# State-space scan tables built once in the first stage and kept in DRAM, with side work beside the projections re-timed

**Profiler page.** How to read it: one execution, slowest core, us unless ns; L and a number is a source line. 1 busy time by engine, 2 the same in 40 slices (tenths; PEclk the granted TensorE clock), 3 DMA queues, 4 the chain that set the end, 5 groups by cost and what they waited for, 6 DMA issues and landing times.

```text
span 2749.5 us, 38237 instructions; the slowest of 8 cores (2727.9 to 2749.5 us)
## 1 busy us (share of the span) xinstructions
PE 2227.5 (81%) x14360; PEld 1236.2 (45%) x14360; DVE 962.0 (35%) x1633; ACT 542.6 (20%) x933; POOL 345.2 (13%) x288
## 2 busy tenths in 40 slices
PE   0467745567766686776999999999999999999998
PEld 0234423334434343443566544554465456445543
DVE  1534158765556752422332224211111211121133
ACT  1224012222211124532321112210011001001111
POOL 0130042244323400000000000000000000000000
PEclk9788967788888898798999999999999999999999
DMA  8134851122122226156565352432443344334342
GB/s 181 49 111 152 143 117 38 34 50 45 42 44 59 52 39 137 32 102 121 100 138 142 66 108 51 85 65 47 81 74 62 62 77 77 61 62 77 62 108 92
DMA packets 54243, 223.05 MB, mean 81 GB/s; under 512 B 8224, under 2 KB 22816, under 8 KB 32160
## 3 DMA queue, kind: packets, MB, share of 16 engines
q0 software_dynamic: 23616, 153.66, 31.3%
q1 hardware_dynamic: 30448, 66.95, 7.5%
HBM read 353.69 MB, written 21.59 MB: 136 GB/s over the span
## 4 chain that ended last, share of the span: by engine, by line
PE 65%; DVE 16%; DMA 8%; ACT 5%; issue 4%; SPq 2%; DVEq 1%; ACTq 0%; POOL 0%; POOLq 0%
PE ps L654 61%; DVE arena L1267 10%; ACT arena L994 2%; DVE arena L1404 2%; SPq L354 2%; DMA arena<-cv 1%; ACT L994 1%; DMA arena<-xp 1%; DVE arena L1279 1%; DVE arena L1275 1%; DMA arena<-xm 1%; PE ps L741 1%; ACT arena L997 1%; DMA arena<-p_v 1%; DMA arena<-vb_d 1%
## 5 line engine op out<-in xcount | busy, mean ns | idle before, releaser
L654 PE MATMUL ps<-arena 128*128 128x432 bf16 (+3 forms) x11376 | 2061.4, 343 | 132.3 <-ACT arena L997 49.4
L654 PEld LDWEIGHTS ps<-arena 128*128 128x128 bf16 x11376 | 1108.7, 99 | 1057.2 <-issue 200.3
L1267 DVE TENSOR_TENSOR arena<-arena 128x432 bf16<-128x432 bf16 (+8 forms) x728 | 342.4, 470 | 553.9 <-ACT arena L994 483.2
L1267 DVE TENSOR_TENSOR arena<-arena,ps 128x512 f32<-128x512 f32 (+4 forms) x340 | 207.3, 610 | 838.1 <-PE ps L654 741.1
L513 POOL TENSOR_TENSOR arena<-arena 128x1152 f32<-128x1152 f32 (+2 forms) x112 | 251.1, 2242 | 314.2 <-ACT arena L994 181.5
L994 ACT ACTIVATE arena<-ps 128x432 bf16<-128x432 f32 (+1 forms) x192 | 94.1, 490 | 784.9 <-PE ps L654 784.9
L994 ACT ACTIVATE arena<-ps,arena 128x432 f32<-128x432 f32 (+4 forms) x240 | 130.5, 558 | 504.6 <-PE ps L654 476.0
L994 ACT ACTIVATE arena<-arena 128x1 f32<-128x1 f32 (+5 forms) x127 | 127.4, 1013 | 445.4 <-DVE arena L1267 209.7
L502 POOL DMA_DIRECT2D arena<-p_w x64 | 33.8, 529 | 981.4 <-PE ps L654 842.0
L741 PE MATMUL ps<-arena 128*128 128x288 bf16 (+2 forms) x136 | 31.8, 386 | 123.0 <-DVE arena L1473 123.0
L1279 DVE SCALAR_TENSOR_TENSOR arena<-arena 128x2048 bf16<-128x2048 f32 (+3 forms) x53 | 120.5, 2274 | 23.1 <-ACT arena L994 11.2
(11 more groups left out here) (72 smaller groups left out, 420.5 us busy)
## 6 DMA issues: line engine op xcount, KB each, us to landing
arena<-p_w POOLq DMA_DIRECT2D x64, 1024.0 KB, 8.3
arena<-p_gate POOLq DMA_DIRECT2D x24, 1024.0 KB, 10.4
arena<-xm SPq DMA_DIRECT2D x18, 1024.0 KB, 11.6
y<-arena SPq DMA_DIRECT2D x9, 1024.0 KB, 3.8
arena<-xp SPq DMA_DIRECT2D x8, 1024.0 KB, 6.0
arena<-ck POOLq DMA_DIRECT2D x16, 512.0 KB, 13.2
arena<-cv POOLq DMA_DIRECT2D x16, 512.0 KB, 16.9
arena<-p_wo POOLq DMA_DIRECT2D x8, 1024.0 KB, 22.3
```

Of the source, the lines that this page charges most:

```text
L654: inst = E.matmul(bank(b)[:, 0:n], lhs(kc), rhs(kc), start=kc == 0, stop=kc == KC - 1)
L1267: E.tensor_tensor(out, a, b, op).then_inc(s_dve, did('dve', *name))
```

**Timings so far.**

| | us |
|---|---|
| median of 3 runs | 2768.55 |
| the three runs | 2748.98, 2768.55, 3063.81 |
| the profiled execution, its own time | 2751.07 |
| its span on the slowest core | 2749.5 |
| spans of the 8 cores | 2727.9 to 2749.5 |
| PE busy | 2227.5 (81%) |
| DVE busy | 962.0 (35%) |
| ACT busy | 542.6 (20%) |
| POOL busy | 345.2 (13%) |

**Computes.**

```python
xn = rmsnorm(x, norm1_g)
z = xn @ w_in                    # columns: pool 1024 | ssm 1024 | q 1024 | 3 gates x 2048
# S5 branch: 64 groups of 16 channels, 64 complex states each
dt = exp(log_dt)[:, None]
mag = exp(dt * ar)
abr, abi = mag * cos(dt * ai), mag * sin(dt * ai)
fr, fi = (xr * ar + xi * ai) / den, (xi * ar - xr * ai) / den     # xr = abr - 1, xi = abi
bu = u @ (f * B)                 # complex
h = associative_scan(a * h_prev + bu)                             # complex, over positions
y = Re(C h) + D * u
zg = gelu(y); zg = zg * sigmoid(zg @ glu_w + glu_b)
# pool branch: windows of 2, 4, 8, 16 rows; attention branch: 4 heads on 256 memory tokens
merged = sum_i sigmoid(gate_i) * branch_i @ proj_i
x = x + merged @ w_out
x = x + relu(rmsnorm(x) @ w1) ** 2 @ w2
```

**Patch.**

- **Tables.** The tables of all 8 chunks (cosine, sine and decay, 3 x 128x512 f32) are made in the u stage: POOL computes the phases (`table`: nine operations on 128x512 and a small memset), ACT takes two sines (`tables`), SP stores them in a new DRAM tensor (`store_tab`, 0.79 MB). In the later stages SP loads one chunk's tables at side step 9 (`load_tab`). The table operations on DVE and the sines on ACT leave the side steps. The panels u1 to u3, k0 and k1 are now issued between POOL's tables.
- **Parameters.** Their loads go first in SP's queue and the computation goes ahead of the first tile on DVE and ACT. It is done on stacked tiles: one sine for four arguments, the powers in three doublings, the factors in one go: some 62 DVE operations where there were about 165.
- **Side steps.** PER = 10. `K` is made at j = 2, `Xp` at 4, `Xm` at 7, `Hprev` at 9, and `y` of a chunk at j = 1 of the next. Beside the pool projection only 20 of the 24 units have a side step. POOL's matrices move to j = 3, 5 and 7.
- **Buffers.** Three `xin`, four buffers of keys, three of values. Values are computed after mc = 2 and 5, not 3 and 7.
- **The start of the pool projection.** ACT and POOL no longer wait for the stores of keys and values; DVE waits for one of them in its first `windows`. The first two `pool_state` loads go out at the start of i = 4, and the copy `pool_old` leaves the start.

Cut to its core:

```diff
-PER = 11
+PER = 10
 # SP: loads, and the tables' way to DRAM and back
             def load_x(i):
-                if i >= 2:
-                    E.wait_ge(s_dve, at('dve', 'nrm', NORM[i - 2]))
+                if i >= 3:
+                    E.wait_ge(s_dve, at('dve', 'nrm', NORM[i - 3]))
+            def store_tab(ch):
+                E.wait_ge(s_act, at('act', 'tab', ch))
+                E.dma_start(out=tab_d[ch], in_=tst[ch % 2].rearrange("p a b c -> p (a b c)")).then_inc(...)
-            for i in range(2, 6):
+            for i in range(3, 6):
                 load_x(i)
+                if i > 3:
+                    store_tab(i - 4)
                     if nx < 19 and (i == 2 or mc % 2 == 1):
                         load_x(nx)
                         nx += 1
+                    if i < 2 and mc % 2 == 1 and i * 4 + mc // 2 < 6:
+                        store_tab(2 + i * 4 + mc // 2)
+                if ch < 7 and j == 9:
+                    E.wait_ge(s_dve, at('dve', 'Hprev', ch))
+                    load_tab(ch + 1)
-            E.wait_ge(sem('o_kv'), 32)
...
 # POOL
+            def table(ch):
+                if ch >= 2:
+                    E.wait_ge(sem('o_tab%d' % (ch % 2)), at('o_tab%d' % (ch % 2), ch - 2))
+                out = tst[ch % 2]
+                tt(tph, bc(phin[:, ch * 4:ch * 4 + 4], 128), bc_mid(ciota, 4), ALU.mult)
+                for q, name in ((1, 'tabi'), (0, 'tabr')):
...
+                    E.tensor_scalar_add(trd, tph, MAGIC).then_inc(s_pool, did('pool'))
+                    E.tensor_scalar_add(trd, trd, -MAGIC).then_inc(s_pool, did('pool'))
+                    tt(out[:, q], tph, trd, ALU.subtract, name, ch)
+            E.wait_ge(s_dve, at('dve', 'phin'))
+            E.wait_ge(s_act, at('act', 'rho8'))
+            E.wait_ge(sem('c_cols'), 16 * 7)
+            for ch in range(8):
+                table(ch)
+                if ch < 5:
+                    put_panel()
             def v_seq(sq):
-                if sq >= 2:
-                    E.wait_ge(s_pe, at('pe', 'so', sq - 2))
+                if sq >= 3:
+                    E.wait_ge(s_pe, at('pe', 'so', sq - 3))
...
 # PE, side steps
+                if j == 1 and 0 < ch <= 8:
+                    ssm_out(ch - 1)
                 if j == 0:
                     ssm_matrices(ch)
-                if j == 3:
+                if j == 2:
+                    ssm_kernel(ch)
+                if j == 4:
                     E.wait_ge(sem('upre'), at('upre', ch))
                     ssm_state(ch, 'Xp', upre, 128, 128)
-                if j == 6:
+                if j == 7:
                     ssm_state(ch, 'Xm', um[ch % 2], CC, CC)
-                if j == 9:
-                    ssm_out(ch)
 # ACT, in the u stage, after copy_T at the odd places
+                        if i < 2 and i * 4 + mc // 2 < 6:
+                            tables(2 + i * 4 + mc // 2)
 # DVE
-                if j == 0 and ch < 8:
-                    tt(tq[0], bc(chunk4(phin, ch), 128), bc_mid(ciota, 4), ALU.mult)
-                    cp(tq[1].bitcast(I32), tq[0])
-                    cp(Ri, tq[1].bitcast(I32))
-                    tt(Ri, tq[0], Ri, ALU.subtract, 'tabi', ch)
...
-                if j == 2:
-                    E.tensor_scalar_add(tq[0], tq[0], 0.25).then_inc(s_dve, did('dve'))
...
```

More of the change, by code:

```diff
@@ L164, in emit @@
         back('C', g0_)
+        mvst = [alloc('C', [512]) for _ in range(2)]
+        back('C', g0_)
         xs2 = alloc('C', [D], BF16)
@@ L201, in emit @@
             SLOT['M%d' % k] = alloc('M', [4096], BF16)
-        xin = [alloc('Q', [D]) for _ in range(2)]
+        xin = [alloc('Q', [D]) for _ in range(2)] + [xin2]
+        mkst = [alloc('Q', [256]) for _ in range(2)]
         back('Q', int(114.375 * KB))
@@ L346, in emit @@
         D3 = (0, 1, 2)
+        beside_pool = {}
+        for i in range(8):
+            for g in range(3):
+                if g > 0 or i % 2 == 1:
+                    beside_pool[(i, g)] = len(beside_pool)
         def side_of(k):
@@ L1035, in act_program @@
                 copy_T(i)
-            parameters()
+                if i % 2 == 1:
+                    tables(i // 2)
             for i in range(5):
@@ L1538, in gated_merge @@
                         beside(mc, gi)
[L1539 to L1540 removed]
+            gated_merge('pool', lambda mc, gi: side(20 + mc * 3 + gi))
+            for k in range(68, 92):
                 side(k)
```

409 lines of the change are left out of this document (220 added, 189 removed).

**Effect.** The edit saved 4.4% of the run time.

The changed kernel is faster: 0.956 of the time of the kernel before, with a 95% interval of 0.945 to 0.966. The median of its runs is 2690 us, but in two of them, 2735 and 2978, one die's clock was lower than the other's; the two left took 2633.5 and 2644.7 us. The profiled execution is the one of 2644.72 us, span 2643.2. Against the span of before, 2749.5, that is 106 us, where the prediction had 166.

A forecast was written before the change was run, and what follows sets the result against it. Up to 1396 us a chain from engine to engine bounds the kernel, then PE; 2751 - 16 (u) - 67 (pool projection) - 53 (pool merge) - 7 (q, GLU) - 23 (attention) = 2585 us, range 2515 to 2665.

The forecast's parts named there:

- Start of `u`: At the front: with fewer DVE parameter operations, `u` starts at 62 us instead of 78.9.
- u stage: Start and u stage: 51 us won ahead, 35 given back in five longer turns; net -16 us.
- rule on table loads: u stage: a drain of 1.38 us per table switch would add 14 us, sum 2599; left out.
- Values: Rest of u, keys and values, before the pool projection: same code, 0 us.
- Pool projection: Its start and stage: 26 from an earlier first window, 22 table operations, 6 and 13 more; -67 us.
- Pool merge: Pool merge: a cycle of 64 us for 10 units, 307 us instead of 360; -53 us.
- q and GLU: q, GLU: no merge products on DVE, 100 us instead of 107; -7 us.
- Attention: Sequences' attention: a third value buffer lets loads out one mc earlier and shortens two waits; -23 us.
- Late `Hprev`: Rival, merge: POOL's matrices fall on both `turn_in`s, 74 us a chunk; 2633, or 2648 with pool projection loss; chance 0.13.
- PE alone: Rival: only PE's work is left, 57 us a chunk in the merge, and more won in u; 2525; chance 0.13.
- throttled u stage: Rival, u stage: POOL's tables at 28 us each hold up u; 2666, with half of it 2625; chance 0.18.
- Slower: Rival, u stage: POOL's table operations of 5 us or more delay the u panels; 2808; chance 0.02.

The follow-up runs named there:

- Experiment 2: The changed kernel with x loads one turn earlier and the tables' arithmetic on DVE instead of POOL: span 2582.6 us.
- experiment 11: Changed kernel with earlier x loads, tables on DVE, earlier `Xm`, keys and values staged in free tiles, values at old places: 0.923 of the kernel before, span 2530.6 us.
- experiment 4: The changed kernel without POOL's scan matrices `V` and `Z` of chunks 1 to 7 (outputs not the layer's): span 2542.5 us, six cycles 330.8.
- experiments 3 and 5: The changed kernel with the state's six products moved from step 6 to step 3 (six cycles 396.2 us), or to step 0 (379.7, span 2610.8).
- experiment 8: The changed kernel with two value buffers instead of three: span 2663.5 us, from `y` of chunk 7 to the end 1750.2.

**Why the prediction was right, and where it missed.**

The kernel is faster by over 2%, and 2644.7 us lies in the range of 2515 to 2665, 60 us above the 2585 forecast; two thirds of the gain came. By the steps:

*Start of `u`*, 62: measured 68.44. The cause is a step that I had not followed: SP's load of tile 5 stands behind the store of table 0, and POOL's first table took 20 us. Experiment 2 starts `u` at 60.2.

*u stage.* The load of tile 6 went out at 79.17 (74 forecast), and from there to the third token range it took 137.8 us, where before's 98.1 (124.89 to 222.95) and the 35 of my sum make 133. Net 10 us less won than forecast, half from each. The turn of 17.8 us was well described as a serial ring, with two table loads of 1.28 in it, though two turns took 23.6 and 26.4. "The third `xin` is worth nothing" is borne out for the ring by the times, not by a run: each load of tiles 6 to 12 went out at least 12 us after the tile two places ahead was scaled, so two buffers would have let it go as early. POOL's table, taken as 12 us, costs 13.1 or more, and is the limit at once when the loads are moved. Of the rule on table loads: at 133.93 the load takes 1.28 us and the sine begins 1.29 after it, so the drain of 1.38 us that the Trainium skill (ScalarE: Activation LUTs, "What ACT_TABLE_LOAD costs") adds isn't there; the trace disagrees with it as before.

*Values*, +5.4 instead of 0: not settled. PE waits 18.3 us for `p_v` here, 15.0 before, but experiment 11 moved the blocks and gained nothing.

*Pool projection.* The first window came 18.9 us earlier counted from the end of values (21.6 against 40.5 us behind it), between my 26 and the 12 that I gave for a store landing 22 us after its issue; it landed after 20. The rest, 41 forecast, brought 35.

*Pool merge*, -53 forecast, -12.6 measured: the step that missed. Some 28 of the 40 us are the cycle's length (4.8 cycles of 69.9 instead of 64); the other 12 I put down to the count, since the stage is four whole cycles and a part (806.50 to 868.00, 61.5 us) that holds most of a cycle's waits; no run shows that. My cycle was 27.6 us of PE and 36 of DVE. PE's part is 22.2 (664.09 to 686.31, the end of `Xp`), better than forecast by luck, which hides a part of DVE's miss. DVE's is 48.5 (to 734.82). Its pieces: 5.4 us until DVE begins, since its product stands behind those of the unit after `Xp` (left out of the sum); the carry 7.2 for 1.6; the state 5.5 for 2.2 (in two of five cycles 1.87); `zg` 3.2 for 2.1; the other pieces 27 for 30. What was mis-sized is the price of the small products with two SBUF inputs, and the reason is the move: the change puts POOL's matrices at steps 3, 5 and 7 with DVE's steps 4 to 7 beside them. Before, the carry (852.00, 1.4 us for six) came just as POOL was done:

```profile
842.63 8.18 POOL L513 TENSOR_TENSOR arena<-arena 128x1152 f32<-128x1152 f32 x3
```

I had read the products at 128x512 beside POOL in the earlier trace rows, and priced the smaller ones by their size. They are priced by POOL's operations: six products of 8 elements, each waiting for one before it, take 1.2 us each on the mean beside operations of 2.1 to 2.9 us, and 0.26 without (experiment 4); 64 elements 0.9 to 1.7 against 0.31 (experiments 3 and 5). In the one cycle read singly three of the six end just behind an operation of POOL. I had weighed the exclusive lock of the port pair (the Trainium skill, SBUF — State Buffer, "SBUF: two separate sides") for the tables in the u stage, as a price of DVE's scaling. There it showed on the other side, in POOL's first table, which took 20 us instead of 13.1. It belonged above all to the merge's small products, and there the trace agrees with it: the product at 707.53 ends with POOL's operation. Experiment 4 takes the sharing away, and 11.0 us with it on the mean of six cycles, 13.1 on that of the five up to `y` of chunk 6.

*q and GLU* -12.3 (-7): no run isolates it. *Attention* -26.7 (-23, and 28.5 in experiment 8) and *rest* -0.3 (0): the mechanism of the first is shown, the sizes are within 6 us.

*The rivals.* "Late `Hprev`", 74 us a cycle and 2633 to 2648, describes what happened better than the forecast did: 70 us, and 2645. Its reason, POOL's matrices on the two `turn_in`s, is right in kind and mostly wrong in place: the first `turn_in`, four of whose six products read PSUM, took 4.7 us in the cycle shown and 5.3 to 7.0 in the others, no more than the 7.3 forecast, and the second 4.7; what POOL held up most stood between the two. "PE alone" asked for 57 a cycle; without POOL's matrices it is 55 to 59. Of the throttled u stage, priced at 40 or 81 us, 5 us came in the turns. "Slower" is worded against its own sum: 2808 is 2751 plus u's 207 less the 150 won elsewhere, so it keeps that gain; with the 150 gone too it would be 2958.

**What to carry to other kernels.**

Price an operation by what runs beside it, not by its size: ask of each step that a change moves which other engine's steps now stand beside it, and count dependent instructions rather than elements; a place where the engine is idle is cheap only if its partner on the port is still too. When a stage is a ring (load, compute, store, next load in one queue), find the instruction in the queue that doesn't belong to the ring before adding a buffer: here one load put one turn ahead was worth some 40 us, and the third buffer, by the times of issue, nothing in the ring without it. Behind each limit taken away here the next one stood close: POOL's tables behind SP's ring, the shared port behind the order.

**What the runs showed of the hardware.**

- Six dependent DVE products of 128x8 took 7.2 us beside POOL's 128x1152 products, 1.55 without; the same six on POOL's own queue 1.2.
- In the carry of one cycle three products waited out an operation of POOL (1.84, 2.40 and 1.92 us, each ending within 0.1 us behind it), and between them stood products of 0.17 us (710.03).
- It goes both ways: POOL's scalar operation on 128x512 took 1.49 us alone and 3.3 to 3.4 while DVE scaled a tile (3.43 for the next one):

```profile
31.50 3.32 POOL L634 TENSOR_SCALAR arena<-arena 128x512 f32<-128x512 f32 x1 [0.18 <-POOL arena L553]
...
43.47 1.49 POOL L634 TENSOR_SCALAR arena<-arena 128x512 f32<-128x512 f32 x1 [0.15 <-POOL arena L632]
```

- The same operation takes 0.43 us on DVE, the product of that size 0.69 against 1.26.
- A DVE product with an input in PSUM kept its time beside POOL (1.49 us for two at 691.76, and the same when POOL was still).
- The store of 0.5 MB of values took 20 us to land (340.01 to 360.18) beside the panels. An x tile of 1 MB took 7.0 us at 122.23 and 16 at 95.82, a table's store and a weight panel going out beside it.
